# Five tiles loaded beside the output stage, value pages dealt 3,2,3,2,2,2,2, and the last squares split

**Profiler page.** How to read it: one execution, slowest core, us unless ns; L and a number is a source line. 1 busy time by engine, 2 the same in 40 slices (tenths; PEclk the granted TensorE clock), 3 DMA queues, 4 the chain that set the end, 5 groups by cost and what they waited for, 6 DMA issues and landing times.

```text
span 2058.1 us, 31364 instructions
## 1 busy us (share of the span) xinstructions
PE 1952.7 (95%) x13442; PEld 1683.9 (82%) x13442; DVE 991.7 (48%) x1674; ACT 152.9 (7%) x352; POOL 446.1 (22%) x391
## 2 busy tenths in 40 slices
PE   5899999989998999999999999999999999999997
PEld 2567777646663778999999999999888889989997
DVE  3020301100005379769898688886444444444443
ACT  1010012101002100000011100000000000000000
POOL 0003432530000124313333211212111111222110
PEclk9999999998999999999999999999999999999999
DMA  9979994996889899999999999999999999999993
GB/s 385 422 315 412 375 359 154 351 391 248 327 323 366 339 382 388 393 420 420 421 411 420 421 421 421 421 418 415 421 421 421 421 421 404 421 422 397 421 419 133
DMA packets 121092, 785.17 MB, mean 382 GB/s; under 512 B 13361, under 2 KB 17585, under 8 KB 34433
## 3 DMA queue, kind: packets, MB, share of 16 engines
q1 hardware_dynamic: 65520, 447.37, 53.5%
q0 software_dynamic: 55440, 335.86, 40.2%
HBM read 777.90 MB, written 5.28 MB: 381 GB/s over the span
## 4 chain that ended last, share of the span: by engine, by line
PE 71%; DMA 26%; DVE 1%; issue 1%; POOL 1%; ACT 0%; SPq 0%; DVEq 0%
PE PS L1130 22%; DMA ring<-peer_v 17%; PE PS L798 15%; PE PS L1144 13%; PE PS L998 6%; DMA ring<-u_tiles 6%; PE PS L684 3%; PE PS L739 2%; DMA ring<-w_ada 2%; PE PS L1103 2%; PE PS L818 1%; DMA ring<-cache_v,pg_i 1%; PE PS L936 1%; POOL ring L413 1%; PE PS L1048 1%
## 5 line engine op out<-in xcount | busy, mean ns | idle before, releaser
L1144 PE MATMUL PS<-big,ring 128*128 128x160 f32 x4096 | 580.9, 302 | 33.8 <-DMA ring<-peer_v 33.2
L1144 PEld LDWEIGHTS PS<-big,ring 128*128 128x128 f32 x4096 | 560.3, 190 | 54.1 <-DMA ring<-peer_v 53.4
L1130 PE MATMUL PS<-hT,ring 128*128 128x160 f32 x3968 | 551.8, 300 | 7.2 <-DMA ring<-u_tiles 7.0
L1130 PEld LDWEIGHTS PS<-hT,ring 128*128 128x128 f32 x3968 | 541.0, 190 | 12.1 <-issue 12.0
L1554 DVE SCALAR_TENSOR_TENSOR big<-ring,big 128x2048 f32<-128x2048 f32 x128 | 300.9, 2351 | 315.7 <-DMA ring<-peer_v,uidx 315.5
L1543 DVE SCALAR_TENSOR_TENSOR ring<-ring,big 128x2048 f32<-128x2048 f32 x128 | 291.3, 2291 | 105.5 <-DMA ring<-peer_u,uidx 103.7
L798 PE MATMUL PS<-hT,ring 128*128 128x288 f32 x1344 | 335.6, 410 | 1.8 <-DMA ring<-w_pq 1.8
L429 POOL DMA_INDIRECT ring<-peer_u,uidx x128 | 177.9, 1390 | 696.8 <-DVE ring L1543 422.6
L798 PEld LDWEIGHTS PS<-hT,ring 128*128 128x128 f32 x1344 | 255.0, 191 | 81.9 <-issue 13.3
L429 POOL DMA_INDIRECT ring<-peer_v,uidx x128 | 142.2, 1111 | 529.9 <-DVE big L1554 254.5
L998 PE MATMUL PS<-big,ring 128*128 128x288 f32 x512 | 130.3, 413 | 0.0
(11 more groups left out here) (272 smaller groups left out, 1016.9 us busy)
## 6 DMA issues: line engine op xcount, KB each, us to landing
ring<-peer_v SPq DMA_DIRECT2D x128, 1024.0 KB, 14.6
ring<-u_tiles SPq DMA_DIRECT2D x124, 1024.0 KB, 13.6
ring<-w_ada SPq DMA_DIRECT2D x96, 1024.0 KB, 10.0
ring<-w_in SPq DMA_DIRECT2D x26, 1024.0 KB, 8.8
ring<-w_out SPq DMA_DIRECT2D x16, 1024.0 KB, 6.9
ring<-w_pq SPq DMA_DIRECT2D x16, 1024.0 KB, 8.1
big<-w_in SPq DMA_DIRECT2D x6, 1024.0 KB, 18.1
big<-u_tiles SPq DMA_DIRECT2D x4, 1024.0 KB, 15.0
```

The lines of the kernel that those rows point to most:

```text
L1130: last = mm(PS[:, bank, 0:ND], tile[:, P * k:P * (k + 1)], hT[:, k, P:NT], start=(k == 0), stop=(k == KC - 1))
L1144: last = mm(PS[:, k // 3, ND * (k % 3):ND * (k % 3 + 1)], ring[:, r, P * k:P * (k + 1)], W[:, n, :], start=(n == 0 and k % 3 == 0), stop=( ...
```

**Timings so far.**

| | before |
|---|---|
| median of 3 runs | 2049.6 us (2048.2 to 2052.07) |
| the profiled execution: time, span | 2059.84 us, 2058.1 us |
| TensorE matmul busy | 1952.7 us (95%) |
| VectorE busy | 991.7 us (48%) |
| ScalarE busy | 152.9 us (7%) |
| HBM over the span | 381 GB/s |
| chain that ended last | PE 71%, DMA 26% |

**Task.**

```python
def _layer(x, c, mixer, ...):
    ada = (jax.nn.silu(c) @ w_ada + b_ada)[:, None, :]
    sh1, sc1, gt1, sh2, sc2, gt2 = jnp.split(ada, 6, axis=-1)
    h = _rmsnorm(x, g_pre_mix) * (1 + sc1) + sh1
    u = h @ w_in                       # q, k, v, forget gate, pooling group
    att, pool, state = mixer(q, k, v, logf, p)
    m = jnp.concatenate([att, pool], axis=-1) @ w_out
    x = x + gt1 * _rmsnorm(m, g_post_mix)
    h2 = _rmsnorm(x, g_pre_ffn) * (1 + sc2) + sh2
    f = _peer(h2, w_peer_q, peer_subkeys, peer_u, peer_v)
    return x + gt2 * _rmsnorm(f, g_post_ffn), state

def _peer(h, w_q, sub_keys, u_tab, v_tab):      # 8 heads, 128 x 128 experts
    q = (hb @ w_q).reshape(...)
    s = einsum(q, sub_keys)            # top 16 of each half, then top 16 of the 256 sums
    act = gelu(einsum('td,thkd->thk', hb, u_tab[eidx]))
    return einsum('thk,thkd->td', softmax(top) * act, v_tab[eidx])
```

**Change tried.** Three of the 16 `w_pq` tiles get buffers of their own (`q_ahead`), loaded after the attention in the middle of the output stage's loads, and so are the `u_tiles` 2 and 3. The squares of the output stage go to four rotating buffers in `hT` instead of sixteen in `uT`, so that `uT` is free for this. The 16 last modulation tiles are loaded in one run, ahead of `sk_in`, and TensorE multiplies seven of them before the squares of x instead of four. The value pages are dealt 3,2,3,2,2,2,2 to the heads instead of 2,2,2,2,3,3,2. At the end, the squares of the first nine chunks wait for these chunks alone (`head_done`), and the gains come after the squares.

```diff
-Q_TILES, KEYS, EARLY = KC, SK, 4
+Q_TILES, KEYS, EARLY, Q_AHEAD = KC, SK, 4, 3
-PAGE_STEPS = (2, 2, 2, 2, 3, 3, 2, 0)
+PAGE_STEPS = (3, 2, 3, 2, 2, 2, 2, 0)
...
+    q_ahead = [vF[:, 0:D], big[:, 16384:18432], big[:, 14336:16384]]
...
-    U0, V0 = Q_TILES - EARLY, Q_TILES + KEYS - EARLY
+    U0, V0 = Q_TILES - Q_AHEAD - EARLY, Q_TILES + KEYS - Q_AHEAD - EARLY
...
         sp.dma_start(kv_out, uT[:, 8:24, :]).then_inc(kv_sent, 16)
-        stream("out", 4)
-        stream("last", 0, 8)
+        stream("out", 4, 8)
+
+        sp.wait_ge(att_done, HEADS)
+        sp.wait_ge(oT_done, 1)
+        for n in range(Q_AHEAD):
+            sp.dma_start(q_ahead[n], w_pq[n]).then_inc(q_ahead_in[n], 16)
+        stream("out", 8, 16)
+        sp.wait_ge(kv_sent, 16)
+        sp.wait_ge(pool_sent, 16)
+        for n in (2, 3):
+            sp.dma_start(early[n], u_tiles[n]).then_inc(early_in[n], 16)
+        stream("out", 16)
+        stream("last")
 
         used_tile(sp, ("O", KC - 1))
         sp.dma_start(skT, sk_in).then_inc(sk_ready, 16)
-        stream("last", 8)
...
-        stream_dense(w_pq, 0, DENSE)
-        sp.wait_ge(sqsum_ready, 1)
-        stream_early(2, 4)
+        for n in range(DENSE):
+            dense_tile(w_pq, Q_AHEAD + n, n)
         sp.wait_ge(x1_ready, 4)
-        stream_early(0, 2)
-        stream_dense(w_pq, DENSE, Q_TILES - DENSE, DENSE)
+        for n in range(2):
+            sp.dma_start(early[n], u_tiles[n]).then_inc(early_in[n], 16)
+        stream_dense(w_pq, DENSE, 8, Q_AHEAD + DENSE)
+        dense_tile(w_pq, Q_TILES - 1, Q_TILES - Q_AHEAD - 1)
...
             fn(uT[:, n, :], PS[:, n % 4, 0:NT], ACT.Copy)
-            fn(uT[:, KC + n, :], PS[:, n % 4, 0:NT], ACT.Square).then_inc(emptied[n % 4], 1)
+            if n >= 4:
+                a.wait_ge(sq_added, n - 3)
+            fn(hT[:, 1 + n % 4, :], PS[:, n % 4, 0:NT], ACT.Square).then_inc(emptied[n % 4], 1)
...
-        r, i = dense_slot(V0 + KEYS - 1)
-        a.wait_ge(used[r], PEER.used0[r] + i + 1)
         for part, (k0, k1) in enumerate(F_CHUNKS):
             if part:
-                a.wait_ge(fg_ready, 1)
+                r, i = dense_slot(V0 + KEYS - 1)
+                a.wait_ge(used[r], PEER.used0[r] + i + 1)
+            else:
+                a.wait_ge(head_done, 1)
...
             ada_tile(5 * KC + k)
-            if 3 <= k < 7:
-                pe.wait_ge(sq_ready, k - 1)
-                for m in range(4 * (k - 3), 4 * (k - 2)):
+            if 6 <= k < 10:
+                pe.wait_ge(sq_ready, k - 4)
+                for m in range(4 * (k - 6), 4 * (k - 5)):
...
         for n in range(Q_TILES):
-            r, i = dense_slot(n)
...
-            arrived(pe, PEER, r, i)
-            chunk(r, bank, hT, h2_ready if n == 0 else None).then_inc(used[r], 1)
+            if n < Q_AHEAD:
+                pe.wait_ge(q_ahead_in[n], 16)
+                tile, freed = q_ahead[n], q_ahead_used
+            else:
+                r, i = dense_slot(n - Q_AHEAD)
+                arrived(pe, PEER, r, i)
+                tile, freed = ring[:, r, :], used[r]
+            chunk(tile, bank, hT, h2_ready if n == 0 else None).then_inc(freed, 1)
...
+                if n == KEYS - 1 and k == F_CHUNKS[0][1] - 1:
+                    last.then_inc(head_done, 1)
...
-        r, i = dense_slot(V0 + KEYS - 1)
-        dve.wait_ge(used[r], PEER.used0[r] + i + 1)
+        dve.wait_ge(fsq_ready, 1)
+        gain_chunks(0, 9)
+        dve.wait_ge(fsq_ready, 2)
         gain_chunks(9, 15)
...
-        dve.wait_ge(fsq_ready, 1)
-        own(gain_chunks(0, 9))
-        dve.wait_ge(fg_ready, 1)
```

More of the change, by code:

```diff
@@ L263, in build @@
     early_used = sem("early_used")
+    q_ahead_in = [sem(f"q_ahead_in{n}") for n in range(Q_AHEAD)]
+    q_ahead_used, sq_added = sem("q_ahead_used"), sem("sq_added")
     ahead_in = [sem(f"ahead_in{n}") for n in range(AHEAD)]
@@ L267, in build @@
     ones_set, fresh_used = map(sem, ("ones_set", "fresh_used"))
-    sums_ready, fvar_ready, froot_ready, spread_ready, half_kept, fsq_ready, fg_ready = map(sem, (
-        "sums_ready", "fvar_ready", "froot_ready", "spread_ready", "half_kept", "fsq_ready", "fg_ready"))
+    sums_ready, fvar_ready, froot_ready, spread_ready, half_kept, fsq_ready, head_done = map(sem, (
+        "sums_ready", "fvar_ready", "froot_ready", "spread_ready", "half_kept", "fsq_ready", "head_done"))
     UNITS = 2 * HEADS
@@ L359, in _, with dense_tile @@
         sp.dma_start(kv_out, uT[:, 8:24, :]).then_inc(kv_sent, 16)
-        stream("out", 4)
-        stream("last", 0, 8)
+        stream("out", 4, 8)
[10 more added lines that the diff above has]
+        stream("last")
         used_tile(sp, ("O", KC - 1))
         sp.dma_start(skT, sk_in).then_inc(sk_ready, 16)
-        stream("last", 8)
         def stream_dense(table, first, count, skip=0):
+            slots = [(r, (first + n) // DENSE) for n in range(DENSE) for r in ((first + n) % DENSE,)]
             with sp.Fori(0, count // DENSE) as i:
[L370 to L377, removed]
-        stream_dense(w_pq, 0, DENSE)
-        sp.wait_ge(sqsum_ready, 1)
-        stream_early(2, 4)
+                for n, (r, turn) in enumerate(slots):
+                    sp.wait_ge(used[r], i + (PEER.used0[r] + turn))
+                    sp.dma_start(ring[:, r, :], table[i * DENSE + (skip + n)]).then_inc(landed[r], 16)
+        def dense_tile(table, n, at):
+            r, i = dense_slot(at)
+            sp.wait_ge(used[r], PEER.used0[r] + i)
+            sp.dma_start(ring[:, r, :], table[n]).then_inc(landed[r], 16)
+        for n in range(DENSE):
+            dense_tile(w_pq, Q_AHEAD + n, n)
         sp.wait_ge(x1_ready, 4)
-        stream_early(0, 2)
-        stream_dense(w_pq, DENSE, Q_TILES - DENSE, DENSE)
+        for n in range(2):
+            sp.dma_start(early[n], u_tiles[n]).then_inc(early_in[n], 16)
+        stream_dense(w_pq, DENSE, 8, Q_AHEAD + DENSE)
+        dense_tile(w_pq, Q_TILES - 1, Q_TILES - Q_AHEAD - 1)
         stream_dense(u_tiles, U0 + EARLY, KEYS - EARLY, EARLY)
@@ L607, in _ @@
         for n in range(Q_TILES):
-            r, i = dense_slot(n)
             bank = 5 + n % 2 if n < 4 else (n - 4) % 3
-            a.wait_ge(used[r], PEER.used0[r] + i + 1)
+            if n < Q_AHEAD:
+                a.wait_ge(q_ahead_used, n + 1)
+            else:
+                r, i = dense_slot(n - Q_AHEAD)
+                a.wait_ge(used[r], PEER.used0[r] + i + 1)
             keep_q(n, bank).then_inc(emptied[bank], 1)
@@ L791, in _, with chunk @@
         last.then_inc(lf_done, 1)
-        def chunk(r, bank, src, groups_ready=None):
+        def chunk(tile, bank, src, groups_ready=None):
             for k in range(KC):
@@ L797, in chunk @@
                     pe.wait_ge(groups_ready, k // 4 + 1)
-                last = mm(PS[:, bank, 0:NT], ring[:, r, P * k:P * (k + 1)], src[:, k, :],
+                last = mm(PS[:, bank, 0:NT], tile[:, P * k:P * (k + 1)], src[:, k, :],
                           start=(k == 0), stop=(k == KC - 1))
@@ L807, in project @@
             r = TILES[key].slot
-            chunk(r, bank, src).then_inc(used[r], 1)
+            chunk(ring[:, r, :], bank, src).then_inc(used[r], 1)
         def k_page(n, pair):
@@ L1037, in _ @@
             ada_tile(5 * KC + k)
-            if 3 <= k < 7:
-                pe.wait_ge(sq_ready, k - 1)
-                for m in range(4 * (k - 3), 4 * (k - 2)):
+            if 6 <= k < 10:
+                pe.wait_ge(sq_ready, k - 4)
+                for m in range(4 * (k - 6), 4 * (k - 5)):
                     last = mm(PS[:, 6, 0:NT], ones, hT[:, m, :], start=(m == 0), stop=(m == KC - 1))
-                if k == 6:
+                if k == 9:
                     last.then_inc(ssq_done, 1)
@@ L1415, in _ @@
             dve.wait_ge(emptied[n % 4], OUT_FILLS[n % 4] + 2 + n // 4)
-            own(v.tensor_tensor(sqsum, sqsum, uT[:, KC + n, :], ALU.add))
+            own(v.tensor_tensor(sqsum, sqsum, hT[:, 1 + n % 4, :], ALU.add))
+            dve.sem_inc(sq_added, 1)
             if n == 8:
@@ L1629, in _ @@
         dve.sem_inc(lists_kept, 1)
-        r, i = dense_slot(Q_TILES - 1)
+        r, i = dense_slot(Q_TILES - Q_AHEAD - 1)
         dve.wait_ge(used[r], PEER.used0[r] + i + 1)
@@ L1704, in gain_chunks @@
             return last
-        r, i = dense_slot(V0 + KEYS - 1)
-        dve.wait_ge(used[r], PEER.used0[r] + i + 1)
+        dve.wait_ge(fsq_ready, 1)
+        gain_chunks(0, 9)
+        dve.wait_ge(fsq_ready, 2)
         gain_chunks(9, 15)
         v.tensor_scalar(fg[:, 15, 0:P], PS[:, 5, 0:P], G2[:, 15, 0:1], None, ALU.mult)
-        v.tensor_tensor(fg[:, 15, P:ND].rearrange("p (b i) -> p b i", i=NQ),
-                        PS[:, 5, P:ND].rearrange("p (b i) -> p b i", i=NQ),
-                        G2[:, 15, 1:NROW].unsqueeze(2).broadcast_to([P, NB, NQ]), ALU.mult).then_inc(fg_ready, 1)
-        dve.wait_ge(fsq_ready, 1)
-        own(gain_chunks(0, 9))
-        dve.wait_ge(fg_ready, 1)
```

(3 more changed lines are left out.)

**Outcome.** The edit saved 0.55% of the run time.

| | before | after |
|---|---|---|
| median of 5 runs | 2050.1 us (2048.2 to 2057.18) | 2040.92 us (2038.24 to 2041.95) |
| ratio of the times | | 0.9945, 95% interval 0.9928 to 0.9963 |
| the profiled execution: time, span | 2059.84 us, 2058.1 us | 2040.68 us, 2038.9 us |
| TensorE matmul busy | 1952.7 us (95%) | 1945.1 us (95%) |
| HBM over the span | 381 GB/s | 384 GB/s |

By the ratio, 11.3 us of 2050.1 are gone (7.6 to 14.8); the two medians differ by 9.2 us, which lies in that interval. The two spans differ by 19.2 us, more than the times do: the profiled execution of before was about 10 us slower than its own median.

The account below looks back on a forecast made before the run. The prediction took the kernel to be bound by transfers from about 750 us on; gains of 5 + 7 + 1.3, about 13 us, taken from 2049.6 gave about 2036.5 us, range 2028 to 2044.

Parts of the forecast that it names:

- 5 us in the value stage: Value stage: three pages in the first head and fewer tiles for late heads win about 5 us.
- 7 us at the hand-over from the output stage to the query tiles: Output stage to query tiles: TensorE starts near 665 us instead of 672.19, winning 7 us.
- 1.3 us in the tail: Tail: of the 1.46 us the final sum of squares waits for ScalarE, about 1.3 us goes.
- the first quarter of h2: Hand-over: it was ready near 665 us, and TensorE would start the query tiles near then.
- the order of the multiplications: Hand-over: modulation tiles consumed before the squares, with three w_pq tiles resident, let TensorE start near 665 us, winning 7 us.
- the 8 us said to be lost there: Value stage, late value pages: roughly 8 us lost, of which about 5 us would be won.
- its slower case: Early three-page heads merely move the page wait forward and added loads delay output tiles: about 2055 us, chance slower 0.05.
- the 1 to 2 us forecast: Value stage, head 3: a wait for the copy of the first group's output costs 1 to 2 us.
- the added loads cost nothing beside the output stage: Output stage: the 5 MB moved there should cost nothing, since 480 to 500 us shows a DMA share of 0.49.
- what is won ahead of the experts reaches the end: Expert stretch: transfer-bound and unchanged, so beginning it earlier counts in full; all gains, 13 us, in series with the end.

**Why the prediction came near, and which of its steps were off.**

The forecast was 13 us faster, as the sum of three gains in series with the end: 5 us in the value stage, 7 us at the hand-over from the output stage to the query tiles, 1.3 us in the tail. Measured are 11.3 us by the ratio 0.9945 (0.9928 to 0.9963). The direction and the three places held, and two of the three terms were mis-sized. That the sum came within 2 us is partly luck: the value stage and the hand-over gave about 5 us less than forecast, and 2.7 us in the first query tiles, which the forecast did not have, and 0.5 us more in the tail made up for most of it.

**Main cause.** TensorE starts the query tiles earlier, because three tiles of the query weights w_pq lie ready when it gets there, and it runs the first of them faster. Against a second profile of the kernel before (span 2050.3 us, close to its median time), the time from the output stage to the first query tile fell from 42.7 to 38.9 us, and the query stage from 136.2 to 133.5: 6.5 us. With 2.9 us in the value stage and 1.8 in the tail these are 11.2 of the 11.4 us by which the span after (2038.9 us) is shorter; the other stages differ by at most 1.3 us each and cancel. With the deal of the pages undone and all else kept, the kernel is still 7.8 us faster than before (ratio 0.9962, 0.9949 to 0.9976); the 6.5 us and the tail's 1.8 lie within that interval. With only the order of the modulation tiles undone, the hand-over is 1.0 us longer and the query stage stays at 133.4; with two u_tiles loaded late again, both stay as they were (38.9 and 133.5). So by elimination the w_pq tiles loaded ahead carry the rest; a kernel with these alone was not run.

**The hand-over, forecast 7 us.** It gave 3.8. The forecast let TensorE start when the first quarter of h2, the normed input of the query tiles and experts, is ready. That step failed: h2's first quarter is ready at about 655.2 us of the trace after, worked out from the ScalarE run that starts at 653.57 (a quarter of its 6.49 us later), and TensorE starts at 660.33. In between the last modulation tiles and `sk_in`, the sub-keys, still land, one tile each 2.5 us, as the timeline after shows (start, us, engine, line, what was read, idle before; PEld is TensorE's weight load, `w_ada` are the modulation tiles):

```profile
650.39 0.12 PEld L706 LDWEIGHTS PS<-ring,prm 128*9 128x9 f32 x8 [2.37 <-DMA ring<-w_ada]
...
652.88 0.13 PEld L706 LDWEIGHTS PS<-ring,prm 128*9 128x9 f32 x8 [2.37 <-DMA ring<-w_ada]
...
655.37 0.13 PEld L706 LDWEIGHTS PS<-ring,prm 128*9 128x9 f32 x8 [2.36 <-DMA ring<-w_ada]
...
657.85 0.13 PEld L706 LDWEIGHTS PS<-ring,prm 128*9 128x9 f32 x8 [2.35 <-DMA ring<-w_ada]
```

The trace before showed this second wait already, right ahead of the one for w_pq: its last modulation tile came to TensorE only at 668.50, 3.7 us ahead of the query tiles. The forecast took the order of the multiplications to be what held these tiles, and it was their loads:

```profile
668.50 0.12 PEld L684 LDWEIGHTS PS<-ring,prm 128*9 128x9 f32 x8 [2.34 <-DMA ring<-w_ada]
```

Transfers filled most of the hand-over (DMA share 0.94 before, 0.98 after, over its whole length), and multiplying the tiles in another order takes no byte out of it. Nor was the missing part to be had by starting without these tiles: with the last six modulation tiles and the wait for `sk_in` put behind the second query tile, TensorE started at h2, 4.9 us earlier, and then spent 5.27 us on these six tiles, which otherwise cost nothing because they fill the wait, and 1.45 us more on the first two query tiles, at a granted clock of 0.91. That kernel took 2042.52 us (ratio 0.9957), no less than the whole change.

**The query tiles, not forecast.** The query stage lost 2.7 us of its length, all of it in the first two tiles. The windows of the ten microseconds ahead of the first query tile and of the first two tiles, in the first profile of before and then in the profile after (TensorE busy is the first column after the length, the granted clock the first number behind the last bracket):

```profile
662.20:672.20 10.00, 4.00 (x25) 0.41 (x25) 5.87 (x15) 6.49 (x16) 0.00 (x0) 0.79 0.83 296
672.20:691.00 18.80, 18.75 (x64) 13.96 (x64) 0.00 (x0) 0.42 (x2) 0.00 (x0) 0.84 1.01 422
```
```profile
650.30:660.30 10.00, 6.37 (x32) 0.50 (x32) 7.91 (x19) 6.49 (x16) 0.00 (x0) 0.66 1.00 391
660.30:676.10 15.80, 15.77 (x64) 12.08 (x64) 0.00 (x0) 0.41 (x1) 0.00 (x0) 1.00 0.88 365
```

Before, the lower clock falls on the query tiles (0.84 over the two of them). After, it falls ahead of them, on modulation tiles that wait for their loads anyway, and the query tiles run at 1.00. All three profiles in which w_pq goes wholly through the ring show 18.2 to 18.8 us for the two tiles; the four with w_pq ahead and the start as in the change show 15.7 to 15.8. That the clock makes the difference is read from the rows; why it falls where it does was not isolated. That it spares the query tiles was no aim of the change, so these 2.7 us are a lucky gain.

**The value stage, forecast 5 us.** It gave about 3: the deal alone, on the kernel before, is 2.9 us faster (ratio 0.9986, 0.9976 to 0.9995), and first to last page took 100.6 us with it against 103.7 in the second profile of before. Two things were off. The first profile of before was a slow sample of this stage (106.6 us): TensorE sat idle for pages for 9.4 us in it and for 7.2 us in the second, so the 8 us said to be lost there were more than usual. And part of the wait moved forward, as the forecast feared for its slower case. After the change the third head, which now reads three pages, waits for a gather of 10.90 us (DMA share 0.99 to 1.02 from 360 to 420 us), at the fourth head TensorE waits 1.5 us for ScalarE's copy of the first group's output (within the 1 to 2 us forecast), and the last pages still land late: GpSimd issues their gathers after TensorE has let go of the slot at 438.86 us, and the last of them takes 14.48 us. Idle for pages and copy is 4.9 us in all, 2.3 less than in the second profile of before. The stage gained by the clock too, which the forecast did not have. These are the windows of the last 16 page matmuls in the second profile of before, then after:

```profile
459.36:462.60 3.24, 3.24 (x17) 0.72 (x18) 0.00 (x0) 0.00 (x0) 0.00 (x0) 0.57 1.02 437
```
```profile
457.46:459.39 1.93, 1.93 (x17) 0.54 (x18) 0.00 (x0) 0.00 (x0) 0.00 (x0) 1.00 0.90 204
```

Why the clock differs here is open: in the changed kernel with the old deal these matmuls ran at 1.00 too.

**The tail, forecast 1.3 us.** It gave 1.8: the last product to the end of the span took 18.3 us before and 16.5 after, in every profile that has the change. The final sum of squares now begins as the last products end, without the 1.46 us of waiting, and its own 4.5 us stayed.

**That the added loads cost nothing beside the output stage** held: that stage took 154.5 to 156.4 us in the eight profiles, with and without them. **That what is won ahead of the experts reaches the end** held too, within the 3 us by which their length varies: from their first to their last product they took 1228.1 to 1231.3 us in all eight, whether they began at 792 or at 809 us. So the 5 MB less to load later were not what was won: the expert stage took 1229.9 us in the second profile of before and 1228.6 after, and with 2 MB of them loaded late again the kernel kept a ratio of 0.9951, where 2.1 MB at 420 GB/s would have cost 5 us.

**What to carry to other kernels.**

In front of a stage with a fixed length, ask which wait ends last at its start, then which wait stands just behind that one: it caps what can be won, here 3.8 of 7 us. Work that fills a wait is free only there; taken out of the wait to start something earlier, it has to be paid (5.27 us for 4.9). And compare the profiled execution with the median of the timed runs before sizing a term from it: in a profile 10 us above the median a term of 3 us was sized at 5.

**What the runs showed of the hardware.**

The granted clock of TensorE fell to 0.50, which is the lower of its two levels (1.2 of 2.4 GHz), in stretches in which TensorE was kept waiting between its tiles. In the first profile of before this stretch lies over the start of the query tiles at 672.19, after the change ahead of their start at 660.33:

```profile
670.00:675.00 5.00, 3.20 (x10) 2.13 (x7) 0.00 (x0) 0.00 (x0) 0.00 (x0) 0.50 0.97 357
```
```profile
653.00:658.00 5.00, 3.83 (x20) 0.26 (x18) 5.00 (x14) 4.43 (x12) 0.00 (x0) 0.50 1.02 426
```

The second profile of before and the profile with the old order of the modulation tiles differ too, in the ten microseconds ahead of the query tiles and then in the two tiles:

```profile
655.90:665.90 10.00, 3.14 (x24) 0.36 (x25) 5.92 (x15) 6.49 (x16) 0.00 (x0) 0.94 0.84 320
665.90:684.40 18.50, 18.47 (x64) 13.80 (x64) 0.00 (x0) 0.41 (x1) 0.00 (x0) 0.85 1.01 424
```
```profile
649.70:659.70 10.00, 5.72 (x49) 0.83 (x42) 8.44 (x20) 6.18 (x16) 0.00 (x0) 1.00 0.85 328
659.60:675.40 15.80, 15.76 (x68) 12.05 (x64) 0.00 (x0) 0.83 (x4) 0.00 (x0) 1.00 0.91 378
```

In the first the engine had been busy for 3.14 of 10 us and the clock was low as the tiles began; in the second, for 5.72, and it did not fall at all. The busy share alone does not settle it: after the change the engine was busy for 6.37 of the 10 us ahead of the tiles, and the clock fell within them (0.66). The Trainium skill, "TensorE: Matmul & The Clock Gate", section "What's actually happening", has the same two levels, the lower one for an idle array; the rows agree on the levels, but in the two stretches shown at the lower one the array was at work for 3.20 and 3.83 of 5 us. A wait can thus be paid twice: in the four profiles in which the low clock reached the first two query tiles, they took 17.25 to 18.78 us, in the four others 15.73 to 15.80.
